# Scattering expert rows with an addition in HBM instead of adding them on the core at the end

## What was changed

The first row of each prompt token in `y_scratch` now begins as the residual row, written where `x_scratch` was written, and the second row (both rows for the samples) begins as zeros, written from a cleared tile during the attention stage. The scatter of each expert adds to the row in HBM instead of overwriting it. `x_scratch` and its reading back are gone; at the end one addition of the two rows gives the sum, with the sample rows last.

```diff
-        x_d = nc.dram_tensor("x_scratch", [TP, D], F32).ap()
...
             sp.wait_ge(s_proj, KD)
+            sp.wait_ge(s_zero, 32)
             for i in RB:
                 sp.dma_start(x[0:rows[i], i], xp_v[i] if i < 4 else xs_v).then_inc(s_x[i], 16)
...
-                    sp.dma_start(x_d[i * P:i * P + P], x[:, i]).then_inc(s_xw, 16)
+                    sp.dma_start(y4[i * P:i * P + P, 0], x[:, i]).then_inc(s_xw, 16)
...
             sp.wait_ge(s_y, NE - 2)
-            for i in range(4):
-                sp.dma_start(x[:, i], x_d[i * P:i * P + P]).then_inc(s_xl, 16)
...
-            sp.dma_start(yk[:, 0, 0], y4[0:P, 0]).then_inc(s_yfirst, 16)
-            sp.dma_start(yk[:, 0, 1], y4[0:P, 1]).then_inc(s_yk[0], 16)
-            for i in range(1, 4):
+            for i in range(4):
                 sp.dma_start(yk[:, i], y4[i * P:(i + 1) * P]).then_inc(s_yk[i], 16)
...
+            link(pool.memset(x[:, 4], 0.0))
+            pool.dma_start(y4[0:TP, 1].rearrange("(i p) d -> p i d", p=P),
+                           x[:, 4].unsqueeze(1).to_broadcast([P, 4, D])).then_inc(s_zero, 16)
+            pool.dma_start(y4[TP:T], x[0:TS, 4].unsqueeze(1).to_broadcast([TS, 2, D])).then_inc(s_zero, 16)
...
                 pool.indirect_dma_start(out=y_d, out_offset=bass.IndirectOffsetOnAxis(ap=ix, axis=0),
-                                        in_=ys[:, j % YB], in_offset=None, bounds_check=last_written, oob_is_err=False
-                                        ).then_inc(s_sc[j], 16)
+                                        in_=ys[:, j % YB], in_offset=None, bounds_check=last_written, oob_is_err=False,
+                                        compute_op=ALU.add).then_inc(s_sc[j], 16)
...
             for e in range(EUN):
                 gather(e, e)
+            pool.wait_ge(s_xw, 16 * 5)
+            pool.wait_ge(s_zero, 32)
...
-            for n, i in enumerate((0, 1, 4, 2, 3)):
+            for n, i in enumerate((0, 1, 2, 3, 4)):
                 pool.wait_ge(s_ms, 10 + n + 1)
...
-            def first(i):
-                if i:
-                    dve.wait_ge(s_yk[i], 16)
-                else:
-                    dve.wait_ge(s_xl, 16 * 5)
-                    dve.wait_ge(s_yfirst, 16)
-                link(dve.tensor_tensor(x[:, i], x[:, i], yk[:, i, 0], ALU.add))
-
-            def second(i):
-                if i == 0:
-                    dve.wait_ge(s_yk[0], 16)
-                dve.tensor_tensor(x[:, i], x[:, i], yk[:, i, 1], ALU.add).then_inc(s_x2, 1)
+            def summed(i, c=slice(0, D)):
+                dve.wait_ge(s_yk[i], 16)
+                dve.tensor_tensor(x[:, i, c], yk[:, i, 0, c], yk[:, i, 1, c], ALU.add).then_inc(s_x2, 1)
...
-            first(0)
-            second(0)
-            first(1)
-            mean_square(0, 0)
-            second(1)
-            normed(0, 0)
-            first(2)
-            mean_square(1, 1)
-            second(2)
-            normed(1, 1)
+            summed(0)
+            mean_square(0)
+            summed(1)
+            normed(0)
+            mean_square(1)
+            summed(2)
+            normed(1)
             samples_summed()
-            first(3)
-            samples_mean_square()
-            mean_square(3, 2)
+            mean_square(2)
             for c in range(2):
-                half = slice(512 * c, 512 * (c + 1))
-                dve.tensor_tensor(x[:, 3, half], x[:, 3, half], yk[:, 3, 1, half], ALU.add).then_inc(s_x2, 1)
-            normed(3, 2)
-            samples_normed()
+                summed(3, slice(512 * c, 512 * (c + 1)))
+            normed(2)
             dve.wait_ge(s_sq, 20)
             dve.tensor_scalar(rstd[:, 3:4], ssq[:, 3:4], mx[:, 3:4], EPS, ALU.add, ALU.add).then_inc(s_ms, 1)
+            samples_mean_square()
             for c in range(2):
-                normed(4, 3, slice(512 * c, 512 * (c + 1)))
+                normed(3, slice(512 * c, 512 * (c + 1)))
+            samples_normed()
```

More of the change, by code:

```diff
@@ L446, in hybrid_step @@
         s_r64 = sem("s_r64")
-        s_yfirst = sem("s_yfirst")
+        s_zero = sem("s_zero")
         s_xw = sem("s_xw")
@@ L646, in _ @@
                 sp.dma_start(yp_v[i], res[:, i]).then_inc(s_out, 16)
-            sp.wait_ge(s_res, 4)
-            sp.dma_start(ys_v.rearrange("b (c d) -> (b c) d", c=16), tail_in[:, 0]).then_inc(s_out, 16)
             for c in range(2):
                 half = slice(512 * c, 512 * (c + 1))
-                sp.wait_ge(s_res, 5 + c)
+                sp.wait_ge(s_res, 4 + c)
                 sp.dma_start(yp_v[3][:, half], res[:, 3, half]).then_inc(s_out, 16)
+            sp.wait_ge(s_res, 6)
+            sp.dma_start(ys_v.rearrange("b (c d) -> (b c) d", c=16), tail_in[:, 0]).then_inc(s_out, 16)
             sp.wait_ge(s_out, 16 * 6)
@@ L1482, in _, with mean_square, normed @@
                     down_of(o + NE, 0, 16 * o + 16 * (NE // EUN))
-            def first(i):
-                if i:
-                    dve.wait_ge(s_yk[i], 16)
-                else:
-                    dve.wait_ge(s_xl, 16 * 5)
-                    dve.wait_ge(s_yfirst, 16)
-                link(dve.tensor_tensor(x[:, i], x[:, i], yk[:, i, 0], ALU.add))
-            def second(i):
-                if i == 0:
-                    dve.wait_ge(s_yk[0], 16)
-                dve.tensor_tensor(x[:, i], x[:, i], yk[:, i, 1], ALU.add).then_inc(s_x2, 1)
-            def mean_square(n, i):
+            def summed(i, c=slice(0, D)):
+                dve.wait_ge(s_yk[i], 16)
+                dve.tensor_tensor(x[:, i, c], yk[:, i, 0, c], yk[:, i, 1, c], ALU.add).then_inc(s_x2, 1)
+            def mean_square(i):
                 dve.wait_ge(s_sq, 15 + i + 1)
                 dve.tensor_scalar(rstd[:, i:i + 1], ssq[:, i:i + 1], EPS, None, ALU.add).then_inc(s_ms, 1)
-            def normed(n, i, c=slice(0, D)):
-                dve.wait_ge(s_rstd, 10 + n + 1)
+            def normed(i, c=slice(0, D)):
+                if i == 0:
+                    dve.wait_ge(s_xl, 16)
+                dve.wait_ge(s_rstd, 10 + i + 1)
                 dve.scalar_tensor_tensor(out=res[:, i, c], in0=x[:, i, c], scalar=rstd[:, i:i + 1], in1=gfin_b[:, c],
@@ L1519, in samples_normed @@
             def samples_normed():
-                dve.wait_ge(s_rstd, 10 + 3)
+                dve.wait_ge(s_rstd, 10 + 5)
                 dve.scalar_tensor_tensor(out=tail_in[:, 0], in0=tail_in[:, 0], scalar=rstd[:, 4:5], in1=tail_in[:, 2],
                                          op0=ALU.mult, op1=ALU.mult).then_inc(s_res, 1)
-            first(0)
-            second(0)
-            first(1)
-            mean_square(0, 0)
-            second(1)
-            normed(0, 0)
-            first(2)
-            mean_square(1, 1)
-            second(2)
-            normed(1, 1)
+            summed(0)
[5 more added lines that the diff above has]
+            normed(1)
             samples_summed()
-            first(3)
-            samples_mean_square()
-            mean_square(3, 2)
+            mean_square(2)
             for c in range(2):
-                half = slice(512 * c, 512 * (c + 1))
-                dve.tensor_tensor(x[:, 3, half], x[:, 3, half], yk[:, 3, 1, half], ALU.add).then_inc(s_x2, 1)
-            normed(3, 2)
-            samples_normed()
+                summed(3, slice(512 * c, 512 * (c + 1)))
+            normed(2)
             dve.wait_ge(s_sq, 20)
             dve.tensor_scalar(rstd[:, 3:4], ssq[:, 3:4], mx[:, 3:4], EPS, ALU.add, ALU.add).then_inc(s_ms, 1)
+            samples_mean_square()
             for c in range(2):
-                normed(4, 3, slice(512 * c, 512 * (c + 1)))
+                normed(3, slice(512 * c, 512 * (c + 1)))
+            samples_normed()
         @block.tensor
```

## The computation

```python
def _back(x, mods, o_attn, o_conv, gate_a, gate_b, w_pa, w_pb, w_o, g_ffn,
          w_rg, b_rg, w_re, b_re, w_gate_e, w_up_e, w_down_e):
    ...
    x = x + gate1 * (merged @ w_o)
    h = _rmsnorm(x, g_ffn) * (1 + scale2) + shift2
    return x + gate2 * _hier_moe(h, w_rg, b_rg, w_re, b_re, w_gate_e, w_up_e, w_down_e)
...
    y_prompt = _rmsnorm(xp, g_final)
    y_sample = _rmsnorm(xs, g_final)
```

## Baseline

| What | Value |
|---|---|
| Time, median of 3 | 789.85 us |
| The profiled execution's own time | 789.53 us |
| Its span on the core | 787.8 us |
| TensorE busy | 694.5 us, 88% of the span |
| VectorE busy | 318.0 us, 40% |
| ScalarE busy | 165.7 us, 21% |
| GpSimd busy | 123.9 us, 16% |
| Moved by DMA | 198.48 MB, mean 252 GB/s |
| HBM read / written | 188.54 MB / 17.40 MB |

### Profiler output for the unedited kernel

How to read it: one execution, slowest core, us unless ns; L and a number is a source line. 1 busy time by engine, 2 the same in 40 slices (tenths; PEclk the granted TensorE clock), 3 DMA queues, 4 the chain that set the end, 5 groups by cost and what they waited for, 6 DMA issues and landing times.

```text
span 787.8 us, 12170 instructions
## 1 busy us (share of the span) xinstructions
PE 694.5 (88%) x5003; PEld 532.7 (68%) x5003; DVE 318.0 (40%) x701; ACT 165.7 (21%) x323; POOL 123.9 (16%) x189
## 2 busy tenths in 40 slices
PE   2589999999999999999999999779999988788820
PEld 1289989879899889999997455555565554455500
DVE  2162232135688773322234765425232322211235
ACT  4062222221154442112110111111111111100001
POOL 2400000410006001000000100123333332222112
PEclk9989999999999999999999999769999999988975
DMA  9843546856143438421105972779999999999873
GB/s 293 331 160 140 215 174 267 324 215 222 54 133 118 151 105 331 169 69 67 55 27 177 415 294 87 255 291 400 415 414 413 411 413 417 416 414 416 356 302 151
DMA packets 40399, 198.48 MB, mean 252 GB/s; under 512 B 8174, under 2 KB 8358, under 8 KB 24720
## 3 DMA queue, kind: packets, MB, share of 16 engines
q1 hardware_dynamic: 31088, 175.42, 57.3%
q0 software_dynamic: 8352, 21.81, 8.0%
q10 hardware_dynamic: 904, 0.47, 0.3%
HBM read 188.54 MB, written 17.40 MB: 261 GB/s over the span
## 4 chain that ended last, share of the span: by engine, by line
PE 81%; DMA 6%; DVE 4%; issue 4%; ACT 2%; SPq 1%; POOL 1%; POOLq 0%; DVEq 0%
PE bank L1632 31%; PE bank L1878 16%; PE bank L1833 7%; PE bank L1900 7%; DMA arena<-in_w_in 5%; PE bank L1776 4%; PE bank L1871 2%; PE bank L1773 2%; PE bank L1570 2%; PE bank L1668 2%; PE bank L1731 1%; PE bank L1794 1%; PE bank L1895 1%; DMA arena<-y_scratch 1%; PE bank L1714 1%
## 5 line engine op out<-in xcount | busy, mean ns | idle before, releaser
L1632 PE MATMUL bank<-h_parts,w_parts 128*128 128x260 f32 x2160 | 273.4, 286 | 0.8 <-DVE w_parts L1068 0.6
L1632 PEld LDWEIGHTS bank<-h_parts,w_parts 128*128 128x128 f32 x2160 | 263.8, 189 | 9.9 <-issue 8.2
L1878 PE MATMUL bank<-arena,arena_b 128*64 128x256 f32 x704 | 89.8, 412 | 13.5 <-issue 9.1
L1068 DVE TENSOR_TENSOR w_parts<-arena,w_parts 128x1024 fp32r<-128x1024 f32 x46 | 56.2, 1222 | 71.3 <-ACT w_parts L897 71.1
L1878 PEld LDWEIGHTS bank<-arena,arena_b 128*64 128x64 f32 x704 | 57.6, 148 | 39.5 <-issue 12.3
L1422 DVE TENSOR_TENSOR arena_b<-bank,arena_b 128x128 f32<-128x128 f32 x32 | 9.3, 292 | 129.8 <-ACT arena_b L1000 129.7
L897 ACT ACTIVATE w_parts<-arena 128x1024 fp32r<-128x1024 f32 x46 | 48.4, 1052 | 55.9 <-DMA arena<-in_w_in 41.9
L829 POOL DMA_INDIRECT y_scratch<-arena_b x32 | 33.2, 1037 | 161.9 <-DVE arena_b L1447 154.4
L1833 PE MATMUL bank<-arena,arena_b 128*128 128x512 f32 x128 | 56.7, 597 | 0.0
L1878 PE MATMUL bank<-arena_b 128*64 128x256 f32 x320 | 40.1, 407 | 6.1 <-issue 5.3
L1900 PE MATMUL bank<-arena,arena_b 128*64 128x512 f32 x176 | 42.3, 593 | 0.8 <-DVE arena_b L1428 0.8
(11 more groups left out here) (301 smaller groups left out, 761.1 us busy)
## 6 DMA issues: line engine op xcount, KB each, us to landing
arena<-in_w_gate_up SPq DMA_DIRECT2D x44, 1024.0 KB, 29.1
arena<-in_w_in SPq DMA_DIRECT2D x46, 512.0 KB, 4.9
arena<-in_w_ada SPq DMA_DIRECT2D x22, 1024.0 KB, 7.2
arena<-in_w_down SPq DMA_DIRECT2D x20, 1024.0 KB
arena_b<-in_w_gate_up SPq DMA_DIRECT2D x20, 1024.0 KB
arena_b<-in_w_down SPq DMA_DIRECT2D x20, 512.0 KB
arena_b<-in_x_prompt SPq DMA_DIRECT2D x8, 512.0 KB, 7.8
arena_b<-q_scratch POOLq DMA_DIRECT2D x3, 1024.0 KB, 5.7
```

Source lines behind the costliest of these rows:

```text
L1068: dve.tensor_tensor(w_parts[:, n % 2, 1], ring[:, n % WRING], w_parts[:, n % 2, 0], ALU.subtract).then_inc(s_wlo, 1)
L1632: ins = pe.matmul(ps[s][:, 0:HALF], w_parts[:, n % 2, wp, k], h_parts[:, hp, k, s * HALF:(s + 1) * HALF], start=(k == 0 and hp == 1), stop ...
L1878: ins = pe.matmul(ps[2 + b][R * hh:R * hh + R, 0:2 * P], hTe[:, b, c * P + jj * R:c * P + jj * R + R], w_gu[slot][jj][:, c, :, hh * P:(hh ...
```

## Expected

The prediction took the DMA engines to bound the expert stage and VectorE the end. It summed 789.85 + 10.5 - 2.7 + 1 = 798.7 us and forecast 798.5 us, between 788 and 809 us.

## On the chip

Slower: a run takes 0.83% more time than it did.

The changed kernel takes 796.08 us against 790.09 us before, both medians of four runs; the ratio is 1.0083 with a 95% interval of 1.0067 to 1.0098. The change makes the kernel 6.0 us slower. One of the four executions of the changed kernel took 1757.9 us and is left out of the ratio; the three others lie between 795.84 and 796.3 us. The profiled execution took 796.3 us, with a span of 794.5 us, 6.7 us more than before. TensorE's mean granted clock was 0.947 of full speed in both profiles.

A forecast was written before the change was run, and what follows sets the result against it.

The forecast's parts named there:

- Reading before writing: Expert stage: the adding scatter reads 4.26 MB of rows before writing them, delaying the weights on full DMA engines; 10.5 us.
- The last scatter: End of the experts: the last scatter stands bare on the path, and its reading before writing adds about 1 us.
- The end: After the scatters: three additions of 1.23 us leave VectorE's queue (3.7 us), one us returns as waits; 2.7 us gained.
- What was said to cost nothing: The 2 MB of `x` no longer read back and the 2 MB of zeros lie where nothing waits for them.
- The rival that the forecast named: Expert stage: old-row reads overlap other transfers, only the end changes, about 787 us; faster by over 0.3% had chance 0.17.

## Review

### Why the prediction was right

The main cause of the slowdown is the adding scatter: with the overwriting scatter put back alone, and everything else as changed, the kernel took 784.6 us in place of 796.08 us. It costs 11.5 us (10.6 us if each of the two is counted from the kernel before as it ran beside it), and the shorter end pays back 5.0 us. Its cost goes with the bytes, and it arises because the DMA engines limit the expert stage: with pieces of half the width the addition cost 4.8 us (784.83 against 780.03 us), and with half of the weights left out it cost 1.4 us (756.3 against 754.91 us), of which the profiles show 1.3 us behind the last scatter.

**Reading before writing, forecast 10.5 us.** The forecast took 4.26 MB, the rows of 520 tokens with two experts each, as read once more and divided it by the 416 GB/s at which the stage ran. Measured, the last scatter went out 10.35 us later than before, and 9.53 us later than with the overwriting scatter put back. The size was right, and so was the path: from 520 to 740 us 79.12 MB of weights came in where it had been 82.11 MB, and TensorE's waits at the gate-and-up products came to 23.4 us, against 15.2 us with the overwriting scatter. That the lost time is the time of a read is argued and not shown: a write that takes longer for every byte would give the same times. The page "DMA: Bandwidth & Descriptors" of the Trainium skill says, under "Rules for kernel authors", that an accumulating DMA reads its destination and writes it later. The trace agrees in time (400 in place of 416 GB/s of counted bytes from 640 to 680 us, at a DMA share of 1.03 and 1.02), though its byte counts show no such read.

**The last scatter, forecast 1 us.** Nothing hides it, since the rows are read right behind it. From its issue to the loads of the rows the time rose from 2.43 to 3.81 us, 1.38 us; with half of the weights left out, from 2.43 to 3.73 us. GpSimd's part of it is 0.57 us, as the instruction grew from 0.98 to 1.55 us.

**The end, forecast 2.7 us shorter.** This is the term that was mis-sized: from the loading of the rows to the last norm of a prompt tile the end became 5.3 us shorter (24.27 to 18.93 us), and 5.0 us to the end of the kernel. The forecast saw three additions of 1.23 us leave VectorE's queue and let 1 us of them come back as waits for ScalarE and GpSimd. On balance none came back. From the first sum's end to the last prompt norm, the stretch fell from 17.40 to 12.81 us: VectorE was busy 13.89 us before and 10.12 us after, 3.77 us less, and its idle time there fell too, from 3.51 to 2.69 us. The windows of these two stretches, first before, then after:

```profile
core 0: us, PE busy (x) PEld busy (x) DVE busy (x) ACT busy (x) POOL busy (x), PEclk, DMA share, GB/s
...
764.53:781.93 17.40, 0.56 (x2) 0.50 (x2) 13.89 (x23) 4.78 (x10) 5.07 (x5) 0.50 0.56 223
```
```profile
775.51:788.32 12.81, 0.56 (x2) 0.50 (x2) 10.12 (x21) 4.78 (x10) 4.18 (x5) 0.50 0.76 306
```

The sample rows, which stood between the third and the fourth tile, now have their norm behind the last tile, off this stretch. The first sum came another 0.75 us sooner after the loads began (6.12 in place of 6.87 us). How the fall in idle time divides between the new order and the shorter queue was not tried.

**What was said to cost nothing.** The zeros, the residual rows written to another place, and the reading back that is gone were put off the path. With the overwriting scatter alone put back the kernel is 4.6 us faster than before. In its profile the stretch from the loading of the rows to the last prompt norm took 19.27 us, 5.0 us less than before, and the last scatter was issued at 756.05 us, 0.8 us later than before. So less than 1 us is left for all of them, and the runs vary by more. That a slower scatter makes later gathers late does happen (TensorE waited 1.6 us for gathers among the experts), but with each gather issued one expert earlier the kernel still took 795.99 us.

**The sum.** 798.5 us was forecast and 796.08 us measured; the 2.4 us between them are close to the 2.6 us by which the gain of the end was set too small. The two other terms were off by less than 0.4 us (10.35 for 10.5, 1.38 for 1). The rival that the forecast named, in which the extra reading overlaps the weights for nothing and the kernel takes about 787 us, did not hold in this kernel; with half of the weights left out the addition did cost next to nothing among the experts.

### What to carry to other kernels

An addition that a scatter makes in HBM was not free here: its cost came near to counting its rows twice, once read and once written, at the rate of the stage (4.26 MB at 416 GB/s). So ask whether the DMA engines have time for it where the scatter runs. In the stage that was bound by streaming weights, the addition that left VectorE landed on the limit; with half of the weights left out, in a stage bound by TensorE, it cost little more than what stands behind the last scatter. When a change of this kind loses, look for the part of it that may stand by itself: here the end became 5.3 us shorter, by three additions that left it and by a new order. How much of that can be had without the adding scatter, which took the additions over, was not tried.

### What the runs showed of the hardware

- If the adding scatter reads its rows, no byte count shows it: HBM reads were 186.44 MB in the whole kernel, with the addition and with the overwriting scatter put back alike. What did grow is the time of the queue's packets (39.8 in place of 26.2 us of 16 engines).
- A DMA share of 1.0 doesn't tell by itself that the engines are the limit. The changed kernel with half of the weights shows 1.00 at 313 GB/s from 640 to 680 us, while TensorE is busy all of the 40 us; the kernel before, with all weights, shows 1.02 at 416 GB/s, and TensorE is busy 33.27 of 40 us. The rate and the waits have to be read with the share.
- The scatter instruction on GpSimd takes 1.59 us in the median with the addition and 1.01 us without it, and the width doesn't change that: 1.59 us with pieces of 1 KB too.
